# One attention unit of 128 rows for the sample rows of a body's four heads

## The chip, the cores and the metric

The kernel runs on one core of a Trainium2 chip. The metric is the device time of one launch in microseconds. Its engines are named as in the profile: PE is TensorE (PEld its weight loads), DVE is VectorE, ACT is ScalarE, POOL is GpSimd, SP is SyncE. Each runs its own list of instructions in order and waits on semaphores of the others.

## The reference, cut to what matters

One layer of an encoder is run for 256 prompt rows and 32 sample rows, 288 in all, width 2048, in float32: a gated FFN, a mixer with three groups of attention heads, a second FFN. What is computed in the mixer:

```
h = rmsnorm(x); z = h @ w_in
A: 12 query heads, 4 key heads; a learned index picks a quarter of the keys for each row; softmax over those
B: 10 query heads, 2 key heads, a window of keys, a sink logit for each head in the softmax
C: 10 heads with keys of their own, clipped relative bias, no sink
prompt rows: s = rmsnorm(q) . rmsnorm(k) * scale + bias, over the chunk's own and earlier keys
sample rows: the same over 128 cached keys and the 32 new ones (160 keys)
x = x + concat(A, B, C) @ w_out
```

## The kernel before, in words

**Big products.** All weight products are made from two parts. A weight strip of 128 output columns is loaded (`raw`), ACT writes its upper part (`w_hi`, line 1060), DVE the rest (`w_lo`, line 1371), and PE makes three matmuls of 288 columns for each of its tiles of 128 rows (lines 605 to 607). Nearly all of the program is this, strip after strip.

**Attention bodies.** Two heads are a pair: head 0 in partitions 0 to 63, head 1 in partitions 64 to 127. A body is two pairs, p=0 and p=1, so four heads. Bodies 0 to 4 hold a pair of C and a pair of B (`cb`), bodies 5 to 7 two pairs of A (`a`). The rows of a pair fall into three units: r=0, prompt rows 128 to 255 against 256 keys; r=1, prompt rows 0 to 127 against 128 keys; r=2, the 32 sample rows against 160 keys. So a body has six units, `u = 3*p + r`. Each unit goes through the same steps:

- `scores` (PE, line 692): for each head one matmul, the head's 64 partitions of `q_n` as weights (always 128 columns, padded with zeros for r=2) and its keys streamed. A float32 matmul is two instructions in the trace. `qk_done` counts units.
- `smax` (DVE, lines 1452 to 1474): per head, scale times scores plus bias into `s_buf`; the negative maximum (1460 with the mask of the index for A, 1464 else); for B two tiny operations for the sink.
- `exps` (ACT, 1117), per head, with the sum.
- `inverse` (DVE, 1482 to 1488): reciprocal of the sum, and the multiplication of both heads.
- `turn_p` (PE): transposes of `s_buf`, 1 to 4 full ones (707), or for r=2 four of 32 rows (709, 710). ACT copies them to `p_t` (1132, or 1134 and 1135).
- `out_v` (PE): values times `p_t`, two heads side by side in PSUM (725; for r=2 lines 728 and 730, eight instructions).
- After a pair's three units, ACT and DVE write the output's two parts (`out_hi` 1140, `out_lo` 1493).

**Queries.** A query strip's product is read by DVE into `z_q[p]` (line 1395), counted by `evac`. POOL's `place_q` then squares it (1899, counted by `set_sq`), and writes the queries with gain and scale to `q_n[p]` (1877, counted by `qn_rdy`). PE sums the squares over each head (`set_sums`, line 669: six matmuls of two instructions for a body's two pairs, each with 128 weight columns and 2 streamed), from which the scales of the scores are made (ACT 1103 and 1105 with a load of the square root's table, DVE 1413 and 1415). The scores of p=0 wait for `qn_rdy` of p=0 alone, those of p=1 for that of p=1. POOL also makes the key squares, stores caches, and loads each pair's bias windows (`load_bias`, 1848).

**Order.** It is written out by hand. In bodies 0 to 3 a body's steps are spread behind the four strips (kc, qc, qb, vc) of the next body: `attention` on PE, `attention_pairs` on ACT and DVE. Bodies 4 to 7 are `last_bodies`: slots v = 0 to 13, three to a body, each a piece of strip work on PE (some 30 tiles by three matmuls; from v=9 on 24 matmuls, of the output projection) and then two units' scores, the outputs of units scored two slots ago, the transposes of those scored one slot ago, and `set_sums` for the next body. The two query strips of body j+5 end with slots 3j+1 and 3j+2, and the body's first scores stand behind the piece of slot 3j+3. DVE reads `z_q[1]` (`whole(j, 1)`) in slot 3j+2, behind that slot's `smax` and one half of a `w_lo`.

Of the kernel before, what the change touches and what calls it, by code (L numbers as in the profile page):

```python
# [113 lines left out]
def encoder_step(nc, x, cak, cav, caki, cbk, cbv, cck, ccv, w_in, w_out, qk_norm, sinks, c_bias, t5_bias,  # L114
# [17 lines left out]
    with ctx:  # L132
# [38 lines left out]
        mean_hd2 = sb("mean_hd2", [P, 2])  # L171
        eps = sb("eps", [P, 1])
        qk_cols = sb("qk_cols", [P, 6])
        sink_rows = sb("sink_rows", [P, 2, 5])
        neg_sinks = sb("neg_sinks", [P, 2, 5])
        rstd = sb("rstd", [P, NT])
# [51 lines left out]
        bias_rev = [sb(f"bias_rev{s}", [P, 2, T_P]) for s in range(2)]  # L228
        idx_acc = [first_rows[:, 0:2 * P], first_rows[:, 2 * P:3 * P], sb("idx_acc2", [P, PAST + T_S])]
# [62 lines left out]
        set_sq = sem("set_squares_ready")  # L292
        key_sq = sem("key_squares_and_upper_part_ready")
# [16 lines left out]
        bias_ld = [sem("bias_loaded0"), sem("bias_loaded1")]  # L310
        bias_rdy = sem("bias_ready")
# [36 lines left out]
        NKEY = [T_P, P, PAST + T_S]  # L348
        KEY0 = [0, 0, T_P]
# [113 lines left out]
        RUN0 = 4 * 6  # L463
# [25 lines left out]

        def s_slot(U, u):  # L490

            return (U + u) % 4 if isinstance(U, int) and U >= RUN0 else u % 2

# [16 lines left out]
        def scale_col(p, r):  # L510

            return 4 * p + 2 * r if r < 2 else 8 + 2 * p
# [83 lines left out]
        def _(pe):  # L596
# [82 lines left out]
            def settled():  # L679

                pe.sem_inc(pe_passed, 1)

            def scores(U, r, b, q, kt, paired):

                if not (paired and b == 1) and not (isinstance(U, int) and U < 1):
                    pe.wait_ge(s_add, U)
                if r == 2:
                    settled()

                for c in range(2):  # L690
                    half = slice(c * HD, (c + 1) * HD)
                    mm = pe.matmul(bank_s[c][:, b * T_P:b * T_P + NKEY[r]], q[half, FULL[r]],  # L692
                                   kt[half, KEY0[r]:KEY0[r] + NKEY[r]], start=True, stop=True)
                mm.then_inc(qk_done, 1)

            def turn_p(U, r, b, slot):
                pe.wait_ge(p_rdy, U + 1)
                if not (isinstance(U, int) and U < 2):
                    pe.wait_ge(c_done, U - 1)
                m = ROWS[r]  # L700
                if r == 2:
                    settled()
                for c in range(2):
                    if r < 2:
# [3 lines left out]
                    else:  # L708
                        pe.transpose(bank_t[b][:, c * P:c * P + m], s_buf[slot][0:m, c, 0:P], ident[0:m, 0:m])
                        mm = pe.transpose(bank_t[b][0:T_S, (2 + c) * P:(2 + c) * P + m], s_buf[slot][0:m, c, P:P + T_S],  # L710
                                          ident[0:m, 0:m])
                mm.then_inc(t_done, 1)

            def out_v(U, r, pr, v):
                pe.wait_ge(c_done, U + 1)
                if r == 0 and not (isinstance(pr, int) and pr < 1):

                    pe.wait_ge(olo_rdy, pr)
                out = [bank_o[c * HD:(c + 1) * HD, TOK[r]] for c in range(2)]
                cols = [slice(c * HD, (c + 1) * HD) for c in range(2)]  # L720
                if r < 2:
                    nk = NKEY[r] // P
                    for kc in range(nk):
                        for c in range(2):
                            mm = pe.matmul(out[c], v[:, kc, cols[c]], p_t[r][:, c * nk + kc, :], start=(kc == 0), stop=(kc == nk - 1))  # L725
                else:
                    for c in range(2):
                        pe.matmul(out[c], v[:, 2, cols[c]], p_t[r][:, c, 0:T_S], start=True, stop=False)
                    for c in range(2):
                        mm = pe.matmul(out[c], v[:, 3, cols[c]], p_t[r][:, 2 + c, 0:T_S], start=False, stop=True)  # L730
                mm.then_inc(pv_done, 1)

            def attention(body, turn, piece, sums):

                U, pr = body * 6, body * 2
                kt, v = [kt_c, kt_b], [v_c, v_b]

                def sc(u):
                    p, r = divmod(u, 3)
                    if r == 0:  # L740
                        pe.wait_ge(qn_rdy, body * 2 + (p + 1))
                        if p == 0:
                            pe.wait_ge(qk_rdy, body + (KEY_NORMS + 1))
                    if u == 2:
                        pe.wait_ge(kc_rdy, body + 1)
                    scores(U + u, r, u % 2, q_wide[p], kt[p], True)

                def tp(u):
                    turn_p(U + u, u % 3, u % 2, u % 2)

                def pv(u):
                    p, r = divmod(u, 3)
                    if u == 0:

                        pe.wait_ge(m_free, turn + 1)
                        pe.wait_ge(vc_ld, body * 16 + 16)
                    out_v(U + u, r, pr + p, v[p])
# [20 lines left out]
                tp(5)  # L778
                for u in range(3, 6):
                    pv(u)  # L780

            def last_bodies():
# [3 lines left out]
                def wo(j, s, first, last):  # L786
                    ph, ks = phase["wo"], order[first:last]
                    n, bank = strip_no(ph, j, s), wo_bank(j, s)
                    if first == 0:
# [6 lines left out]
                        else:  # L796
                            pe.wait_ge(s_add, 8 * 6)
# [35 lines left out]
                def sc(g):  # L833
                    body, u = 4 + g // 6, g % 6
                    p, r = divmod(u, 3)
                    if r == 0:
                        pe.wait_ge(qn_rdy, body * 2 + (p + 1))
                    if g == 0:
                        pe.wait_ge(qk_rdy, body + (KEY_NORMS + 1))
                    if g == 2:  # L840
                        pe.wait_ge(kc_rdy, body + 1)
                    kt = (kt_c, kt_b)[p] if body == 4 else kt_a[:, p, :]
                    scores(RUN0 + g, r, g % 2, q_wide[p], kt, True)

                def tp(g):
                    turn_p(RUN0 + g, g % 3, g % 2, s_slot(RUN0, g))

                def pv(g):
                    body, u = 4 + g // 6, g % 6
                    p, r = divmod(u, 3)  # L850
                    if g == 0:
                        pe.wait_ge(m_free, MISC_A0 + 1)
                        pe.wait_ge(vc_ld, body * 16 + 16)
                    out_v(RUN0 + g, r, body * 2 + p, (v_c, v_b)[p] if body == 4 else v_a[:, :, p * P:(p + 1) * P])

# [171 lines left out]
        def _(act):  # L1027
# [61 lines left out]
            def set_deviation(m, b, keys, pairs):  # L1089
# [12 lines left out]
                c0, c1 = NT + 4 * pairs[0], NT + 4 * pairs[-1] + 4  # L1102
                act.activation(sd[:, 0 if keys else c0:c1], misc_bank(m)[:, 0 if keys else c0:c1], ACT.Sqrt, bias=eps[:, :])
                c0, c1 = NT + 8 + 2 * pairs[0], NT + 8 + 2 * pairs[-1] + 2
                act.activation(sd[0:T_S, c0:c1], misc_bank(m)[0:T_S, c0:c1], ACT.Sqrt, bias=eps[0:T_S, :]).then_inc(m_free, 1)
# [6 lines left out]
            def exps(U, u, sink, sign=1.0):  # L1112
                b, r = u % 2, u % 3
                m, n, slot = ROWS[r], NKEY[r], s_slot(U, u)
                act.wait_ge(mx_rdy, U + u + 1)
                for c in range(2):
                    a = act.activation(s_buf[slot][0:m, c, 0:n], s_buf[slot][0:m, c, 0:n], ACT.Exp, bias=nmax[b][0:m, c:c + 1], scale=sign,  # L1117
                                       accum_out=esum[b][0:m, c:c + 1])
                if sink:
                    a = act.activation(esnk[b][0:m, :], snk[b][0:m, :], ACT.Exp)  # L1120
                a.then_inc(e_rdy, 1)

            def copy_t(U, u, turned=None):
                b, r = u % 2, u % 3
                act.wait_ge(t_done, U + (turned or u + 1))
                if not (isinstance(U, int) and U + u < 3):

                    act.wait_ge(pv_done, U + (u - 2))
# [4 lines left out]
                else:  # L1133
                    act.activation(p_t[r][:, 0:2, 0:T_S], pt[:, 0:2, 0:T_S], ACT.Copy)
                    a = act.activation(p_t[r][0:T_S, 2:4, 0:T_S], pt[0:T_S, 2:4, 0:T_S], ACT.Copy)
                a.then_inc(c_done, 1)

            def out_hi(U, p, tile):
                act.wait_ge(pv_done, U + (3 * p + 3))
                act.activation(o_hi[:, tile, :, :], two_rows(bank_o[:, 0:NT]), ACT.Copy).then_inc(ohi_rdy, 1)  # L1140
# [27 lines left out]
            def attention_pairs(body, turn, splits, tiles, sums):  # L1168

                U = body * 6  # L1170
# [866 lines left out]
```

## Time and profile before

| | us |
|---|---|
| median of 3 runs (lowest, highest) | 1932.82 (1930.53, 1934.15) |
| the profiled execution's own time | 1932.51 |
| its span, from first to last instruction | 1930.9 |
| PE busy, share of the span | 1921.0, 99% |
| DVE busy | 1169.5, 61% |
| ACT busy | 847.5, 44% |
| POOL busy | 88.4, 5% |

Busy time of PE is counted from modelled ends, so a chain of matmuls without a gap is 100%. What a matmul takes from the program is the distance between its start and the next one's start, not its own duration: the big ones last 0.29 us each and start every 0.12 us. A POOL or DVE row tells its start, its duration, and in brackets how long the engine had stood idle before it, and for whom.

### The profile page before, as it was taken

What the parts mean: (1) busy time and instruction counts of PE and PEld (TensorE: products, weight loads), DVE (VectorE), ACT (ScalarE), POOL (GpSimd) and SP (SyncE); (2) the same over time, 40 slices, a digit from 0 to 9 for tenths busy, and PEclk for the clock granted to TensorE, in tenths of its full rate; (3) what the DMA queues carried; (4) which work ended last, traced back from release to release, by engine and by line L of the source; (5) the groups of instructions that cost most, each with busy time, mean ns of one, the idle gap of its engine ahead of it and who ended that gap; (6) DMA issues with size and microseconds to landing.
All of it is one profiled execution on the core that took longest, in us unless ns stands there. A gap on an engine that the chain in (4) does not pass through costs nothing.

```text
span 1930.9 us, 41909 instructions
## 1 busy us (share of the span) xinstructions
PE 1921.0 (99%) x15805; PEld 1900.4 (98%) x15805; DVE 1169.5 (61%) x1790; ACT 847.5 (44%) x1290; POOL 88.4 (5%) x140
## 2 busy tenths in 40 slices
PE   9999999999999999999999999999999999999999
PEld 8999999999999999999998999999999999999999
DVE  7555545555455566599889866555545555455554
ACT  6443334433344345445668644443334433343332
POOL 0000000000000000023432000000000000000000
PEclk9999999999999999999999999999999999999999
DMA  7555555555555555554553455555555555555564
GB/s 267 175 182 170 184 173 184 181 171 174 193 171 182 174 172 180 185 169 150 162 162 116 137 177 181 185 175 170 183 182 182 175 171 182 190 172 175 175 195 158
DMA packets 101274, 339.96 MB, mean 176 GB/s; under 512 B 12149, under 2 KB 16293, under 8 KB 101200
## 3 DMA queue, kind: packets, MB, share of 16 engines
q1 hardware_dynamic: 95856, 329.41, 52.2%
q0 software_dynamic: 2960, 7.45, 1.4%
q10 hardware_dynamic: 2400, 2.33, 0.3%
q8 instruction: 36, 0.59, 0.1%
q14 instruction: 22, 0.18, 0.0%
HBM read 334.45 MB, written 5.28 MB: 176 GB/s over the span
## 4 chain that ended last, share of the span: by engine, by line
PE 94%; DVE 4%; ACT 1%; issue 1%; DMA 0%; SPq 0%; DVEq 0%; ACTq 0%
PE bank L605 30%; PE bank L606 30%; PE bank L607 30%; DVE w_lo L1371 1%; PE bank L692 1%; PE bank L725 1%; PE bank L707 0%; PE bank L669 0%; DMA raw<-in_w_ffn_gate 0%; DVE s_buf L1452 0%; DVE s_buf L1488 0%; ACT w_hi L1060 0%; ACT s_buf L1117 0%; PE bank L907 0%; DVE nmax L1464 0%
## 5 line engine op out<-in xcount | busy, mean ns | idle before, releaser
L605 PE MATMUL bank<-h_hi_and_lo,w_hi 128*128 128x288 f32 x3344 | 962.5, 288 | 2.4 <-DVE g_act L1395 1.2
L606 PE MATMUL bank<-h_hi_and_lo,w_hi 128*128 128x288 f32 x3344 | 957.4, 286 | 0.0
L607 PE MATMUL bank<-h_hi_and_lo,w_lo 128*128 128x288 f32 x3344 | 957.3, 286 | 0.0
L1371 DVE TENSOR_TENSOR w_lo<-raw,w_hi 128x1024 fp32r<-128x1024 f32 x634 | 729.8, 1191 | 202.0 <-ACT w_hi L1060 201.3
L1060 ACT ACTIVATE w_hi<-raw 128x1024 fp32r<-128x1024 f32 x634 | 616.3, 1019 | 288.8 <-PE bank L607 282.7
L605 PEld LDWEIGHTS bank<-h_hi_and_lo,w_hi 128*128 128x128 f32 x3344 | 632.8, 189 | 7.9 <-issue 3.6
L606 PEld LDWEIGHTS bank<-h_hi_and_lo,w_hi 128*128 128x128 f32 x3344 | 633.0, 189 | 0.2
L607 PEld LDWEIGHTS bank<-h_hi_and_lo,w_lo 128*128 128x128 f32 x3344 | 632.9, 189 | 0.0
L605 PE MATMUL bank<-gu_hi_and_lo,w_hi 128*128 128x288 f32 x1376 | 393.5, 286 | 0.0
L606 PE MATMUL bank<-gu_hi_and_lo,w_hi 128*128 128x288 f32 x1376 | 393.5, 286 | 0.0
L607 PE MATMUL bank<-gu_hi_and_lo,w_lo 128*128 128x288 f32 x1376 | 393.5, 286 | 0.0
L605 PEld LDWEIGHTS bank<-gu_hi_and_lo,w_hi 128*128 128x128 f32 x1376 | 260.1, 189 | 0.0
L606 PEld LDWEIGHTS bank<-gu_hi_and_lo,w_hi 128*128 128x128 f32 x1376 | 260.1, 189 | 0.0
L607 PEld LDWEIGHTS bank<-gu_hi_and_lo,w_lo 128*128 128x128 f32 x1376 | 260.1, 189 | 0.0
L1277 ACT ACTIVATE gu_hi_and_lo<-gu 128x288 f32 (+1 forms) x86 | 40.6, 472 | 349.4 <-DVE gu L1693 349.4
L1273 ACT ACTIVATE g_sig<-g_act 128x288 f32<-128x288 f32 x86 | 38.1, 443 | 240.9 <-DVE g_act L1395 240.9
L1733 DVE SCALAR_TENSOR_TENSOR gains_and_x<-bank,gains_and_x 128x288 f32 (+1 forms) x96 | 43.9, 458 | 155.8 <-PE bank L607 154.9
L1395 DVE TENSOR_TENSOR u_act<-bank,rstd 128x288 f32<-128x288 f32 x86 | 39.3, 457 | 122.5 <-PE bank L607 122.5
L1395 DVE TENSOR_TENSOR g_act<-bank,rstd 128x288 f32<-128x288 f32 x86 | 39.4, 458 | 74.8 <-PE bank L607 74.7
L1696 DVE TENSOR_TENSOR gu_hi_and_lo<-gu,gu_hi_and_lo 128x288 f32 (+1 forms) x86 | 39.5, 459 | 71.9 <-ACT gu_hi_and_lo L1277 71.9
L605 PE MATMUL bank<-o_hi_and_lo,w_hi 128*128 128x288 f32 x256 | 73.9, 289 | 0.0
L606 PE MATMUL bank<-o_hi_and_lo,w_hi 128*128 128x288 f32 x256 | 73.2, 286 | 0.0
(205 smaller groups left out, 985.2 us busy)
## 6 DMA issues: line engine op xcount, KB each, us to landing
raw<-in_w_ffn_gate SPq DMA_DIRECT2D x168, 512.0 KB, 4.5
raw<-in_w_ffn_up SPq DMA_DIRECT2D x168, 512.0 KB, 4.6
raw<-in_w_ffn_down SPq DMA_DIRECT2D x96, 512.0 KB, 3.8
raw<-in_w_in SPq DMA_DIRECT2D x74, 512.0 KB, 4.7
raw<-in_w_ffn_down SPq DMA_DIRECT2D x64, 384.0 KB, 4.2
raw<-in_w_out SPq DMA_DIRECT2D x32, 512.0 KB, 4.5
raw<-in_w_ffn_down SPq DMA_DIRECT2D x32, 448.0 KB, 4.4
bias_rev<-bias_vectors POOLq DMA_DIRECT2D x11, 256.0 KB, 4.8
```

The source lines that it names most:

```text
L605: pe.matmul(out, w_hi[b][:, k, :], hi, start=(k == first_k), stop=False)
L606: pe.matmul(out, w_hi[b][:, k, :], lo, start=False, stop=False)
L607: mm = pe.matmul(out, w_lo[b][:, k, :], hi, start=False, stop=(k == last_k))
L692: mm = pe.matmul(bank_s[c][:, b * T_P:b * T_P + NKEY[r]], q[half, FULL[r]], kt[half, KEY0[r]:KEY0[r] + NKEY[r]], start=True, stop=True)
L725: mm = pe.matmul(out[c], v[:, kc, cols[c]], p_t[r][:, c * nk + kc, :], start=(kc == 0), stop=(kc == nk - 1))
L1060: act.activation(w_hi[b][:, k, :], raw_tile(ph, j, s)[:, k, :], ACT.Copy).then_inc(hi_rdy, 1)
L1273: act.activation(g_sig[:, :], g_act[:, :], ACT.Silu).then_inc(sig_rdy, 1)
L1277: act.activation(gu_hi[:, j, :, :], two_rows(gu[:, :]), ACT.Copy).then_inc(guh_rdy, 1)
L1371: dve.tensor_tensor(w_lo[b][:, k, :], raw_tile(ph, j, s)[:, k, :], w_hi[b][:, k, :].bitcast(F32), ALU.subtract)\
L1395: return dve.tensor_tensor(dst, (early_bank(n) or bank_w[b])[rows, cols], rstd[rows, cols], ALU.mult)
L1696: dve.tensor_tensor(gu_lo[:, j, :, :], two_rows(gu[:, :]), gu_hi[:, j, :, :].bitcast(F32), ALU.subtract).then_inc(gul_rdy, 1)
L1733: dve.scalar_tensor_tensor(dst, src[:, 0:NT], factor, xT[:, d, :], ALU.mult, ALU.add)\
```

## The change

The sample rows of all four heads become one unit of 4 x 32 = 128 rows. A body has five units: u=0, 1 are r=0, 1 of pair 0; u=2, 3 those of pair 1; u=4 is the sample rows of both pairs. All counters go by 5 units a body.

- The queries: `q_wide[p]` keeps its 256 prompt columns. Its last 128 columns hold four blocks of 32; head c of pair p has partitions `c*64..` of block `2p+c`, the rest is zero. The scores of unit 4 are two matmuls over all 128 partitions, of pair 0 and pair 1, summed in one PSUM tile.
- POOL: each of the two steps of `place_q` is cut up. The square is one operation over 256 columns and two over 64 partitions by 32 columns; the placing one over 256 columns, and the four sample blocks follow for both pairs in a new `place_sample_q`, each with a wait on the step before. `qn_rdy` of both pairs is given only there. `place_sample_q` waits until unit 4 of the body before is scored.
- `smax`, `exps`, `inverse` of unit 4 have one half of 128 rows by 160 columns where two units had two halves each of 32 rows. The sink operations run on partitions 64 to 127.
- The transposes of unit 4 are two, with full weights. The values: the same eight matmuls of 32 columns as before for both pairs together, into two column ranges of the output bank.
- `set_sums`: still six matmuls a body, now four with pair 1 and two with pair 0 in the last bodies. One scale operation on ACT and one on DVE in place of two.
- The biases of the sample rows have a tile of their own, `bias_s`, loaded by four DMAs on POOL's queue in each body.
- `out_hi` and `out_lo`: pair 0's prompt columns after unit 1; all else after unit 4. In bodies 0 to 3 they are moved ahead of the third strip's split.
- Once: a mask copied to the other three blocks (three DVE operations), two small DVE copies of the sinks early in the program, a constant, and two POOL memsets.

```diff
-                for p in pairs:
-                    for r in range(3):
+                    for r in range(2):
                         c = NT + scale_col(p, r)
                         mm = pe.matmul(misc_bank(m)[:, c:c + 2], sq_wide[1 + p][:, FULL[r]], mean_hd2[:, :], start=True, stop=True)
+                if pairs[-1] == 1:
+                    for p in range(2):
+                        c = NT + S_COL
+                        mm = pe.matmul(misc_bank(m)[:, c:c + 2], sq_wide[1 + p][:, FULL[2]], mean_any[:, :], start=(p == 0), stop=(p == 1))
...
+                if r == 2:
+                    for p in range(2):
+                        mm = pe.matmul(bank_s[0][:, 0:NKEY[r]], q[p][:, FULL[r]], kt[p][:, KEY0[r]:KEY0[r] + NKEY[r]],
+                                       start=(p == 0), stop=(p == 1))
...
                 if r == 2:
-                    settled()
...
+                    pe.transpose(bank_t[b][:, 0:P], s_buf[slot][:, 0, 0:P], ident[:, :])
+                    mm = pe.transpose(bank_t[b][0:T_S, P:2 * P], s_buf[slot][:, 0, P:P + T_S], ident[:, :])
...
+                    for p in range(2):
+                        for kc in range(2):
+                            for c in range(2):
+                                at = T_S * (2 * p + c)
+                                mm = pe.matmul(bank_o[c * HD:(c + 1) * HD, S_OUT[p]], v[p][:, 2 + kc, cols[c]],
+                                               p_t[2][:, kc, at:at + T_S], start=(kc == 0), stop=(kc == 1))
...
 # attention, behind pieces 2 and 3
                 piece(2)
+                sc(4)
+                tp(2)
                 tp(3)
-                sc(4)
-                sc(5)
-                tp(2)
-                for u in range(3):
-                    pv(u)
+                pv(0)
+                pv(1)
                 piece(3)
                 tp(4)
                 set_sums(*sums)
-                tp(5)
-                for u in range(3, 6):
+                for u in range(2, 5):
                     pv(u)
...
 # the units of slot v
-            return (2 * v, 2 * v + 1) if 0 <= v < 12 else ()
+            return [v // 3 * UNITS + u for u in ((0, 1), (2, 3), (4,))[v % 3]] if 0 <= v < 12 else []
...
-            return [group * 6 + u for u in ((0, 1), (2,), (3, 4, 5))[part]] if v >= 2 else []
+            return [group * UNITS + u for u in ((0, 1), (), (2, 3, 4))[part]] if v >= 2 else []
...
 # POOL
+            def place_sample_q(b, gains):
+
+                if not (isinstance(b, int) and b == 0):
+                    pool.wait_ge(qk_done, b * UNITS)
+                    settled()
+                for p in range(2):
+                    for c in range(2):
+                        rows, cols = sample_place(p, c)
+                        ins = pool.tensor_scalar(q_wide[p][rows, cols], z_q[p][rows, T_P:NT], qk_cols[rows, gains[p]:gains[p] + 1], ATTN_SCALE,
+                                                 ALU.mult, ALU.mult)
+                        if c == 0:
+                            ins.then_inc(q_step, 1)
+                            pool.wait_ge(q_step, b * 8 + (7 + p))
+                            settled()
+                    ins.then_inc(qn_rdy, 1)
+                    pool.wait_ge(qn_rdy, b * 2 + (p + 1))
+                    settled()
...
+                pool.tensor_tensor(sq_wide[1 + p][:, 0:T_P], z[:, 0:T_P], z[:, 0:T_P], ALU.mult).then_inc(q_step, 1)
+                for c in range(2):
+                    pool.wait_ge(q_step, b * 8 + (3 * p + 1 + c))
+                    settled()
+                    rows, cols = sample_place(p, c)
+                    ins = pool.tensor_tensor(sq_wide[1 + p][rows, cols], z[rows, T_P:NT], z[rows, T_P:NT], ALU.mult)
+                    if c == 0:
+                        ins.then_inc(q_step, 1)
+                ins.then_inc(set_sq, 1)
...
+                if project == "a":
+                    place_q(b, 1, b * 2 + (a_ph.n0 - 10 + 2), a_squares(b, 1), 0)
+                place_sample_q(b, (4, 2) if project == "cb" else (0, 0))
+                if nxt:
+                    load_bias(nxt[1], at, 1, b)
+                    load_sample_bias(nxt, at, b)
```

## Rows read from the trace of the kernel before

**Rows 1.** The page: busy time, and the chain that ended last.
```profile
PE 1921.0 (99%) x15805; PEld 1900.4 (98%) x15805; DVE 1169.5 (61%) x1790; ACT 847.5 (44%) x1290; POOL 88.4 (5%) x140
...
PE 94%; DVE 4%; ACT 1%; issue 1%; DMA 0%; SPq 0%; DVEq 0%; ACTq 0%
```

**Rows 2.** Waits of PE, whole program: total us, times, longest us.
```profile
PE bank L709 <- DVE z_prep L1488: 1.3, 2, 1.0
PE bank L605 <- DVE g_act L1395: 1.2, 1, 1.2
PE bank L707 <- DVE z_prep L1488: 1.0, 2, 0.7
PE bank L725 <- DVE o_hi_and_lo L1493: 0.9, 2, 0.7
```

**Rows 3.** Windows, bodies 4 to 7: PE, PEld, DVE, ACT, POOL, clock, DMA share.
```profile
1003.00:1092.00 89.00, 86.51 (x793) 79.25 (x792) 78.68 (x256) 69.25 (x186) 17.58 (x24) 0.98 0.41 123
```

**Rows 4.** Timeline of PE in body 2: start us, duration us.
```profile
949.75 0.54 PE L692 MATMUL bank<-kt_c,q_n 64*128 64x160 f32 x4
950.13 0.60 PE L692 MATMUL bank<-kt_b,q_n 64*128 64x256 f32 x4
...
958.48 0.24 PE L709 MATMUL bank<-ident,s_buf 32*128 32x32 f32 x1
...
958.77 0.88 PE L725 MATMUL bank<-p_t,v_c 128*64 128x128 f32 x12
959.48 0.26 PE L728 MATMUL bank<-p_t,v_c 128*64 128x32 f32 x4
...
959.78 0.39 PE L605 MATMUL bank<-h_hi_and_lo,w_hi 128*128 128x288 f32 x1
...
966.25 1.40 PE L669 MATMUL bank<-mean_hd,z_prep 128*128 128x2 f32 x12
```

**Rows 5.** The chain that ended last, near 828 us: start, us.
```profile
827.99 0.48 PE bank L657 x2
```

**Rows 6.** Timeline of PE in bodies 4 to 7.
```profile
1019.30 0.66 PE L707 MATMUL bank<-ident,z_prep 128*128 128x128 f32 x4 [0.69 <-DVE z_prep L1488]
...
1021.24 0.44 PE L607 MATMUL bank<-h_hi_and_lo,w_lo 128*128 128x288 f32 x1
...
1026.28 0.92 PE L692 MATMUL bank<-kt_a,q_n 64*128 64x256 f32 x8
...
1046.56 0.92 PE L692 MATMUL bank<-kt_a,q_n 64*128 64x256 f32 x8
...
1065.73 0.92 PE L692 MATMUL bank<-kt_a,q_n 64*128 64x256 f32 x8
```

**Rows 7.** Groups by shape on DVE, sample units: count, total us, mean ns.
```profile
L1452 DVE SCALAR_TENSOR_TENSOR s_buf<-bank,q_scale,bias_rev 32x160 f32<-32x160 f32 x24 | 7.9, 366 | 0.8 <-PE bank L692 0.8
...
L1488 DVE TENSOR_SCALAR s_buf<-s_buf,einv 32x160 f32<-32x160 f32 x24 | 6.6, 312 | 0.4
...
L1460 DVE CUSTOM_DVE_ANT_0 s_buf<-s_buf,a_mask 32x160 f32<-32x160 f32 x6 | 1.7, 310 | 0.1
```

**Rows 8.** Timeline of DVE in bodies 4 to 7.
```profile
1023.13 0.46 DVE L1395 TENSOR_TENSOR z_q<-bank,rstd 128x288 f32<-128x288 f32 x1
...
1044.47 0.44 DVE L1395 TENSOR_TENSOR z_q<-bank,rstd 128x288 f32<-128x288 f32 x1
...
1046.44 1.20 DVE L1371 TENSOR_TENSOR w_lo<-raw,w_hi 128x1024 fp32r<-128x1024 f32 x1
...
1064.75 0.44 DVE L1395 TENSOR_TENSOR z_q<-bank,rstd 128x288 f32<-128x288 f32 x1
```

**Rows 9.** Timeline of POOL in bodies 4 to 7.
```profile
1018.34 0.50 POOL L1877 TENSOR_SCALAR q_n<-z_q,qk_cols 128x288 f32<-128x288 f32 x1 [0.31 <-POOL z_prep L1899]
...
1045.10 0.73 POOL L1899 TENSOR_TENSOR z_prep<-z_q 128x288 f32<-128x288 f32 x1 [0.79 <-DVE z_q L1395]
1046.14 1.89 POOL L1877 TENSOR_SCALAR q_n<-z_q,qk_cols 128x288 f32<-128x288 f32 x1 [0.31 <-POOL z_prep L1899]
```

More of the change, by code:

```diff
@@ L510, in scale_col, with scale_cols @@
         def scale_col(p, r):
[L512 removed]
+            return 4 * p + 2 * r
+        def scale_cols(pairs):
+            return 4 * pairs[0], (S_COL + 2 if pairs[-1] == 1 else 4)
         @block.sync
@@ L696, in turn_p, with scores @@
[L696 to L700, printed above, removed]
+            def scores(U, u, q, kt):
+                b, r = u % 2, ROWS_OF[u]
+                if b == 0 and not (isinstance(U, int) and U + u < 1):
+                    pe.wait_ge(s_add, U + u)
+                if r == 2:
+                    for p in range(2):
+                        mm = pe.matmul(bank_s[0][:, 0:NKEY[r]], q[p][:, FULL[r]], kt[p][:, KEY0[r]:KEY0[r] + NKEY[r]],
+                                       start=(p == 0), stop=(p == 1))
+                else:
+                    p = PAIR_OF[u]
+                    for c in range(2):
+                        half = slice(c * HD, (c + 1) * HD)
+                        mm = pe.matmul(bank_s[c][:, b * T_P:b * T_P + NKEY[r]], q[p][half, FULL[r]],
+                                       kt[p][half, KEY0[r]:KEY0[r] + NKEY[r]], start=True, stop=True)
+                mm.then_inc(qk_done, 1)
@@ L701, in turn_p @@
+            def turn_p(U, u, slot):
+                b, r = u % 2, ROWS_OF[u]
+                pe.wait_ge(p_rdy, U + (u + 1))
+                if not (isinstance(U, int) and U + u < 2):
+                    pe.wait_ge(c_done, U + (0, 0, 1, 2, 3)[u])
                 if r == 2:
-                    settled()
-                for c in range(2):
-                    if r < 2:
+                    pe.transpose(bank_t[b][:, 0:P], s_buf[slot][:, 0, 0:P], ident[:, :])
+                    mm = pe.transpose(bank_t[b][0:T_S, P:2 * P], s_buf[slot][:, 0, P:P + T_S], ident[:, :])
+                else:
+                    for c in range(2):
@@ L1101, in set_deviation @@
                         act.wait_ge(kinv_rdy, 5)
[L1102 to L1105, printed above, removed]
+                c0, c1 = (NT + c for c in scale_cols(pairs))
+                act.activation(sd[:, 0 if keys else c0:c1], misc_bank(m)[:, 0 if keys else c0:c1], ACT.Sqrt, bias=eps[:, :]).then_inc(m_free, 1)
             def place_v(m, v, cols):
@@ L1112, in exps, with copy_t @@
             def exps(U, u, sink, sign=1.0):
[L1113 to L1120, printed above, removed]
-                a.then_inc(e_rdy, 1)
[L1123 to L1128, printed above, removed]
+                b, r = u % 2, ROWS_OF[u]
+                n, slot = NKEY[r], s_slot(U, u)
+                act.wait_ge(mx_rdy, U + (u + 1))
+                for c in range(1 if r == 2 else 2):
+                    a = act.activation(s_buf[slot][:, c, 0:n], s_buf[slot][:, c, 0:n], ACT.Exp, bias=nmax[b][:, c:c + 1], scale=sign,
+                                       accum_out=esum[b][:, c:c + 1])
+                if sink and r == 2:
+                    a = act.activation(esnk[b][HD:P, 0:1], snk[b][HD:P, 0:1], ACT.Exp)
+                elif sink:
+                    a = act.activation(esnk[b][:, :], snk[b][:, :], ACT.Exp)
+                a.then_inc(e_rdy, 1)
+            def copy_t(U, u):
+                b, r = u % 2, ROWS_OF[u]
+                act.wait_ge(t_done, U + (u + 1))
+                before = (-2, -1, 1, 2, 0)[u]
+                if not (isinstance(U, int) and U + before < 1):
+                    act.wait_ge(pv_done, U + before)
                 pt = bank_t[b][:, :].rearrange("p (t c) -> p t c", t=4)
@@ L1483, in inverse @@
+                slot = s_slot(body * UNITS, u)
+                heads = slice(0, 1 if r == 2 else 2)
+                dve.wait_ge(e_rdy, body * UNITS + (u + 1))
+                if kind == "cb" and p != 0:
+                    rows = slice(HD, P) if r == 2 else slice(0, P)
+                    dve.tensor_tensor(esum[b][rows, heads], esum[b][rows, heads], esnk[b][rows, heads], ALU.add).then_inc(sum_sunk, 1)
                     dve.wait_ge(sum_sunk, body * 3 + (r + 1))
-                dve.reciprocal(einv[b][0:m, :], esum[b][0:m, :]).then_inc(r_rdy, 1)
@@ L1495, in attention_pairs @@
             def attention_pairs(body, splits, reads, tiles, sums, late):
                 for j in range(4):
-                    if j < 3:
-                        smax("cb", body, 2 * j)
-                        smax("cb", body, 2 * j + 1)
-                        reads[j]()
-                        inverse("cb", body, 2 * j)
-                        inverse("cb", body, 2 * j + 1)
-                    else:
-                        out_lo(body, 0, tiles[0])
-                        reads[j]()
+                    units = ((0, 1), (2, 3), (4,), ())[j]
@@ L1507, in attention_pairs @@
+                    for u in units:
+                        smax("cb", body, u)
+                    reads[j]()
+                    for u in units:
+                        inverse("cb", body, u)
+                    if j == 2:
+                        out_lo(body, 0, tiles)
+                    if j == 3:
                         set_inverses(*sums)
@@ L1510, in attention_pairs @@
                         top_keys(*late[j])
-                out_lo(body, 1, tiles[1])
+                out_lo(body, 1, tiles)
             def last_bodies():
@@ L1532, in last_bodies @@
                     j, k = divmod(v, 3)
-                    g0, g1 = run_scored(v)
+                    units = [unit(g) for g in run_scored(v)]
                     if k == 0 and j:
                         scales(MISC_A0 + 2 * j - 1, 0, j + 4)
-                    smax(*unit(g0))
                     if k == 1 and j:
                         scales(MISC_A0 + 2 * j, 1, j + 4)
-                    smax(*unit(g1))
+                    for at in units:
+                        smax(*at)
                     if k < 2 and j:
-                        out_lo(j + 3, k, run_tile(j + 3, k))
+                        out_lo(j + 3, k, [run_tile(j + 3, p) for p in range(2)])
                     if k == 2 and 0 < j < 3:
@@ L1560, in last_bodies @@
                 for p in range(2):
-                    out_lo(7, p, run_tile(7, p))
+                    out_lo(7, p, [run_tile(7, q) for q in range(2)])
             def prep_items(step):
@@ L1650, in place_others @@
                                        -1.0, None, ALU.mult))
+                for c in range(2):
+                    rows = slice(HD + c * T_S, HD + (c + 1) * T_S)
+                    link(dve.tensor_copy(neg_sinks_s[rows, :], neg_sinks[rows, c, :]))
             for i in range(len(FIRST)):
```

286 lines of the change are left out of this document (159 added, 127 removed).

## The prediction

> **What bounds the kernel now.** I read the page first: PE is busy 99% of the span and holds 94% of the chain that ended last [rows 1], so only PE's own instructions, or gaps in them, can move the time. Then PE's waits: all of them in attention are short, 1.3 and 1.0 us for the inverses' probabilities and 0.9 for the lower part of an output [rows 2]; bodies 0 to 3 have only the 0.7 us wait of the first. The windows then show where a new gap can come from: in bodies 4 to 7 DVE is busy 78.7 of 89 us and the mean clock is 0.98, not 1.00 [rows 3]. The timelines of PE, DVE and POOL give the prices and the slack.
>
> **What PE loses.** I price by distances between starts.
> - Scores. A sample unit takes 949.75 to 950.13, 0.38 us [rows 4]; two a body are 0.76. The new unit is two full matmuls of 160 columns. A full float32 matmul of 288 columns advances the chain 0.48 us [rows 5], 1.67 ns a column, so 0.27 each, 0.53, and 0.1 to get in: 0.63. Saved 0.13.
> - Transposes. A sample unit takes 958.48 to 958.77, 0.29 us; two are 0.58. The new unit has two with full weights. Twelve instructions of `set_sums`, which are nothing but weight loads, take 1.33 us, 0.11 each [rows 4]; two are 0.22. Saved 0.36.
> - Values. The same instructions. A sample unit takes 959.48 to 959.78, 0.30 us, of which some 0.12 is the step to the next kind of matmul [rows 4]; that step is paid once, not twice. Saved 0.12.
> - `set_sums` keeps twelve instructions a body. With one unit less there is about one change of kind less in a body; I take 0.06.
>
> Sum 0.67 us a body, 8 bodies: 5.4 us off PE's stream. Bounds: 3.2 (0.4 a body, were the new scores and transposes as dear as those of two pairs of 64 partitions) and 6.6.
>
> A rule that speaks against this: the Trainium skill, "TensorE: Matmul & The Clock Gate", Part 3, says that a weight load overlaps running matmuls only when its row group differs. By it, full-height matmuls would show their loads, three of 0.11 us more in the new scores, 0.33 a body, 2.6 in all, and the time would be 1933.1. This trace speaks against it: the 0.48 us of two full instructions [rows 5] is all streaming.
>
> **Waits that go.** The first body's 0.7 us wait of line 725: pair 0's `out_lo` now stands before a strip's split on DVE, not after it. The 1.0 us wait of line 709 and some 0.4 at the very end of the run: the last slot's softmax is one unit of one half, not two of two. Of a sample unit DVE has 2 x 0.37 for scale and bias, 2 x 0.31 for the maxima and 2 x 0.31 for the product [rows 7]; the new one has one of each instead of four. Together 2.1 us. The 0.7 us wait at 1019.30 [rows 6] stays: there PE waits for pair 1's inverses, and DVE has pair 1's two prompt units (256 and 128 keys) in that slot instead of a sample and a 256 key unit, some 0.2 us more work, and PE is earlier; what PE saves in that slot it waits.
>
> **Waits that come.** POOL's chain to `qn_rdy` is the one that I find late. Before, the first scores of a body needed pair 0's queries alone, placed one slot earlier. Now they need `z_q[1]` read, squared and placed, and two sample blocks placed. From the read's end: 0.2 to start; the square of 256 columns 0.65 (0.73 for 288 [rows 9]); two small squares; the 0.31 to the next step and 0.45 for the placing (0.50 for 288); 0.3; two small placings. No row has a POOL operation of 64 x 32. I bound it by zero and by the 0.50 of the 288 column one, and take 0.16 with 0.17 of waiting between two; four are 1.3. This gives 3.2 us. Then `w_lo`: POOL's placing takes 0.50 at 1018.34 and 1.89 at 1046.14, where DVE's `w_lo` of 1.20 us starts 0.30 behind it [rows 8, 9]. In slots 5 and 8 DVE goes from the read over one short inverse to a `w_lo`, 0.5 us behind the read, so the square is caught: 1.2 more, less what overlaps. I take 4.2 us from the read's end to the scores at all three places.
>
> The Trainium skill, "GPSIMD Engine Reference", Key points, says the same in general: GpSimd shares its SBUF interfaces with VectorE and contends with instructions of two SBUF inputs, as `w_lo` is. If it did not hold for squares too, the waits below would be 3 x 1.2 us less where they are that long, and the time 1928.1.
>
> What stands against these 4.2 us, from the end of the read to the scores, is today 2.7 us (1023.59 to 1026.28), 1.65 (1044.91 to 1046.56) and 0.54 (1065.19 to 1065.73) [rows 6, 8]. The change moves both ends. DVE reads earlier: over the two slots before, a sample `smax` of 1.2 us, a sample inverse of 0.8 to 1.0 and half a sample `smax` go (from [rows 7], four and two of them), and an inverse of 128 keys comes in front, 0.6, with 0.3 of waiting for ACT: 1.8 us (1.6 at the first). PE comes earlier by what it saves in those slots: 0.2, 0.4 and 0.4. So there are 4.1, 3.05 and 1.95 us, and PE waits 0.1, 1.2 and 2.2: 3.5 us.
>
> In bodies 0 to 3 the scores have a whole strip of slack. But `set_sums` wants pair 1's squares, and `z_q[1]` is read just before DVE's two `w_lo` of the third strip. By my order of events they are ready 0 to 0.5 us after PE comes: 0.25 each, 1.0 in all. Sum of new waits: 4.5 us, bounds 0 and 11.
>
> **The rest.** The two early DVE copies of the sinks lie on the path to PE's 1.2 us wait for `g_act` [rows 2]: 0.3. The four bias DMAs a body, some 2.5 us of POOL's issue, fall after the placing; the next thing that POOL owes is the next body's key squares, and in bodies 0 to 3 it has about 5 us there: nothing; if that cover were gone, up to 1 us a body in `set_sums`. The mask's copies, 0.6 us of DVE once, are in body 1, where PE has no late wait: nothing.
>
> **The clock.** At 1021.24 the big matmuls last 0.44 and start every 0.24 us instead of 0.12 [rows 6]: the lower of the two clocks (1.2 instead of 2.4 GHz), after a stretch of small matmuls and gaps, for some 14 matmuls, 1.65 us. The stage with the 2.2 us wait looks much like it. One more fall has perhaps 4 in 10, a second less: 0.7 us.
>
> **Sum**, against the profiled execution's 1932.5: -5.4 -2.1 +4.5 +0.3 +0.7 = -2.0, so 1930.5 us. The median of the runs shown is 1932.8, 0.3 more; I leave that.
>
> **Rivals.**
> 1. *The waits do not come.* POOL's small steps are near nothing, or the square escapes `w_lo`. For it: POOL is busy only 17.6 of 89 us [rows 3]. Against it: 0.54 us of slack at 1065. 1932.5 - 7.5 + 0.3 = 1925.3; with a third of the waits 1926.8. Chance 0.33.
> 2. *The chain of the small POOL steps is long, slower than before.* Place: the same four placings and squares. If a small operation costs the 0.50 of the wide one, four in the chain add 1.4 us: waits of 1.5, 2.6 and 3.6, 7.7 in all; in bodies 0 to 3 two of them add 0.7 each to 0.25, 3.8; and two falls of the clock, 3.3. 1932.5 - 7.5 + 0.3 + 14.8 = 1940.1. It decides once new waits and falls pass 11 us. Chance 0.13.
> 3. *The full-height loads show*, as the row-group rule above says: two more us on PE's stream. Place: unit 4's scores. By rows its bound is the 0.38 us of today's unit twice and 0.1 more, no gain and a loss of 0.1 a body: 1930.5 + 1.8 = 1932.3, by 0.33 a body 1933.1. Chance 0.07.
>
> The forecast's mechanism, a gain on PE of which more than half is given back in waits for POOL, has 0.47: its own range is 1928.5 to 1934.
>
> A measurement of this kernel can tell about 0.2%, 3.9 us, from no change: faster is under 1928.9, slower over 1936.7. Rival 1 lies under it, and 0.05 of the forecast's mass; rival 2 mostly above, 0.12. So faster 0.36, same 0.52, slower 0.12. The range leaves one tenth on either side: 1925 to 1937.
>
> **What would show it.** Right: PE's instructions at lines of the transposes and scores fewer by 2 to 4 a body; the distance taken by small matmuls in bodies 0 to 3 down by 0.5 to 0.7 a body; in PE's waits, a line for the scores waiting on POOL's placing, of about 1 us in slot 6 and 2 in slot 9, none or little in slot 3; POOL's squares stretched by a `w_lo`; no wait of line 725 in the first body and none of 1 us near 1085. Wrong: no wait on POOL in bodies 5 to 7 (rival 1), or one longer than 3 us (rival 2); new scores of over 0.8 us (rival 3); a second low clock stretch of several us would put the time up to 3 us over mine with the steps all right.

## The result and the profile after

| | before | changed |
|---|---|---|
| median (lowest to highest) of 20 runs each, us | 1932.80 (1930.45 to 1935.93) | 1936.49 (1931.80 to 1941.37) |
| the profiled execution's own time, us | 1932.51 | 1940.21 |
| its span, us | 1930.9 | 1938.6 |
| its mean granted TensorE clock | 0.999 | 0.995 |

The ratio is 1.0019, 95% interval [1.0013, 1.0026]: slower by 3.7 us by the medians, where 2.0 faster was forecast. The profiled execution of the changed kernel is itself 3.7 us above its median, so its low clock is more than the usual run's. The page's lines that answer to [rows 1], instructions and the chain:

```profile
PE 1923.6 (99%) x15725; PEld 1905.7 (98%) x15725; DVE 1153.1 (59%) x1714; ACT 835.3 (43%) x1223; POOL 122.5 (6%) x238
...
PE 92%; DVE 4%; issue 1%; POOL 1%; DMA 1%; ACT 0%; POOLq 0%; SPq 0%; DVEq 0%; ACTq 0%
```

PE has 80 instructions fewer, ten a body. POOL has 98 operations more and is now in the chain. PE's waits after, whole program, beside [rows 2]:

```profile
PE bank L714 <- POOL q_n L1957: 5.9, 3, 2.4
PE bank L623 <- DVE g_act L1425: 1.9, 1, 1.9
PE bank L936 <- DVE gu_hi_and_lo L1652: 1.7, 1, 1.7
PE bank L623 <- DVE w_lo L1675: 1.5, 2, 1.3
PE bank L682 <- POOL z_prep L1990: 0.7, 2, 0.4
```

All attention waits of before (L709 1.3, L707 1.0, L725 0.9) are gone, and three of the first scores of bodies 5 to 7 on POOL's last placing have come. Here they are in PE's timeline, with the parts of slot 3 and slot 9 (the number in brackets is the wait before the row):

```profile
1025.86 0.29 PE L625 MATMUL bank<-h_hi_and_lo,w_lo 128*128 128x288 f32 x1
1028.30 1.57 PE L714 MATMUL bank<-kt_a,q_n 64*128 64x256 f32 x8 [2.16 <-POOL q_n L1957]
...
1031.85 0.59 PE L623 MATMUL bank<-h_hi_and_lo,w_hi 128*128 128x288 f32 x1
1032.23 0.45 PE L624 MATMUL bank<-h_hi_and_lo,w_hi 128*128 128x288 f32 x1
1032.47 0.45 PE L625 MATMUL bank<-h_hi_and_lo,w_lo 128*128 128x288 f32 x1
...
1052.31 0.92 PE L714 MATMUL bank<-kt_a,q_n 64*128 64x256 f32 x8 [1.29 <-POOL q_n L1957]
...
1064.96 0.71 PE L708 MATMUL bank<-kt_a,q_n 128*128 128x160 f32 x4
1065.60 0.88 PE L747 MATMUL bank<-p_t,v_a 128*64 128x128 f32 x12
...
1073.11 1.65 PE L714 MATMUL bank<-kt_a,q_n 64*128 64x256 f32 x8 [2.44 <-POOL q_n L1957]
```

Two things stand in it. The waits are 2.16, 1.29 and 2.44 us. And the scores behind the first and the third last 1.57 and 1.65 where those behind the second last 0.92: PE is at its lower clock there, as the big matmuls show that start every 0.24 us behind 1031.85. The windows (PE, PEld, DVE, ACT, POOL, then the granted clock and the DMA share) say how much, and the last answers to [rows 3]:

```profile
1028.00:1035.00 7.00, 6.70 (x31) 6.25 (x32) 4.62 (x17) 4.15 (x13) 4.35 (x9) 0.53 0.26 64
...
1072.00:1079.50 7.50, 6.39 (x29) 5.93 (x30) 4.22 (x17) 3.25 (x13) 3.95 (x9) 0.55 0.29 81
...
48.00:52.00 4.00, 3.62 (x17) 3.63 (x17) 2.78 (x6) 2.80 (x4) 0.00 (x0) 0.60 0.64 211
...
1003.00:1100.00 97.00, 91.07 (x796) 85.64 (x797) 69.88 (x210) 65.27 (x155) 35.73 (x69) 0.93 0.41 123
```

Before's profile has one low stretch, 1021.0 to 1024.3 [rows 6]; this one has four (near 49, 971, 1029 and 1073 us), 20 us together by the trace's record of the clock. How slow a run of the changed kernel is follows its mean clock: the 20 runs have a span of 1931.05 on average at 0.999 (4 runs), 1933.55 at 0.997 (4), 1936.4 at 0.996 (8) and 1938.97 at 0.995 (3); the last one has 1932.2 at 0.998. Runs of before at 0.999 have 1931.3 (19 of the 46 runs that stood beside the experiments), at 0.998 1932.6 (10) and at 0.997 1934.0 (5). So at one mean clock, as far as three digits of it tell, the two kernels are within 0.5 us of each other, and nearly all of the 3.7 us goes with the clock; e4 tests that by an edit.

What PE waits for in slot 3 is in POOL's and DVE's rows, beside [rows 8, 9]:

```profile
1023.35 0.46 DVE L1425 TENSOR_TENSOR z_q<-bank,rstd 128x288 f32<-128x288 f32 x1
...
1024.00 0.61 POOL L1985 TENSOR_TENSOR z_prep<-z_q 128x256 f32<-128x256 f32 x1 [1.35 <-DVE z_q L1425]
...
1024.79 0.23 POOL L1990 TENSOR_TENSOR z_prep<-z_q 64x32 f32<-64x32 f32 x1 [0.18 <-POOL z_prep L1985]
1025.08 1.22 DVE L1401 TENSOR_TENSOR w_lo<-raw,w_hi 128x1024 fp32r<-128x1024 f32 x1
1025.20 1.19 POOL L1990 TENSOR_TENSOR z_prep<-z_q 64x32 f32<-64x32 f32 x1 [0.18 <-POOL z_prep L1990]
...
1026.69 0.48 POOL L1945 TENSOR_SCALAR q_n<-z_q,qk_cols 128x256 f32<-128x256 f32 x1 [0.30 <-POOL z_prep L1990]
1027.47 0.28 POOL L1957 TENSOR_SCALAR q_n<-z_q,qk_cols 64x32 f32<-64x32 f32 x1 [0.30 <-POOL q_n L1945]
1027.96 0.29 POOL L1957 TENSOR_SCALAR q_n<-z_q,qk_cols 64x32 f32<-64x32 f32 x1 [0.20 <-POOL q_n L1957]
```

From the read's end, 1023.81, to the scores' release at 1028.3 it is 4.5 us, and one square of 64 x 32, 0.23 us by itself (1024.79), takes 1.19 with `w_lo` beside it (1025.20).

### The profile page after: what moved, and what is told of

Same layout as the page of the kernel before. It is cut to its first block, busy times and chain, and to the rows that moved or that the text cites. A ratio compares the mean times of both kernels' runs of the same rounds, so it can differ in the third digit from the quotient of the medians.

```text
span 1938.6 us, 41859 instructions
## 1 busy us (share of the span) xinstructions
PE 1923.6 (99%) x15725; PEld 1905.7 (98%) x15725; DVE 1153.1 (59%) x1714; ACT 835.3 (43%) x1223; POOL 122.5 (6%) x238
## 4 chain that ended last, share of the span: by engine, by line
PE 92%; DVE 4%; issue 1%; POOL 1%; DMA 1%; ACT 0%; POOLq 0%; SPq 0%; DVEq 0%; ACTq 0%
PE bank L623 30%; PE bank L624 30%; PE bank L625 30%; DVE w_lo L1401 1%; PE bank L714 1%; DMA bias_rev<-in_c_rel_bias 1%; POOL z_prep L1990 0%; DMA raw<-in_w_ffn_gate 0%; PE bank L747 0%; PE bank L731 0%; DVE p_t L1642 0%; DMA bias_rev<-bias_vectors 0%; POOL z_prep L1985 0%; DVE top L1640 0%; PE bank L927 0%
```

## The experiments

Each was timed in five rounds beside before. On the chip of e1 to e4 before had 1933.02 us (27 runs), on that of e5 and e6 1933.64 (19 runs). The changed kernel was not timed again there, so a run is compared with its 1936.49 (ratio 1.0019 [1.0013, 1.0026]) by way of the ratios to before.

**e1.** Is the wait all in `qn_rdy`'s new place? The prompt queries get it back, and the sample blocks a semaphore of their own, `qs_rdy`, for which only unit 4's scores and DVE's next write of `z_q` wait (POOL's own steps are renumbered):

```diff
-                ... ATTN_SCALE, ALU.mult, ALU.mult).then_inc(q_step, 1)
-                pool.wait_ge(q_step, b * 8 + (3 * p + 3))
+                ... ATTN_SCALE, ALU.mult, ALU.mult).then_inc(qn_rdy, 1)
+                pool.wait_ge(qn_rdy, b * 2 + (p + 1))
...
-                    ins.then_inc(qn_rdy, 1)
-                    pool.wait_ge(qn_rdy, b * 2 + (p + 1))
+                    ins.then_inc(qs_rdy, 1)
+                    pool.wait_ge(qs_rdy, b * 2 + (p + 1))
...
                    if u == 4:
                        pe.wait_ge(kc_rdy, body + 1)
+                        pe.wait_ge(qs_rdy, body * 2 + 2)
```

> The changed kernel with one thing mended: the prompt queries are released by their own semaphore as soon as they are placed, and only unit 4's scores (and the overwriting of z_q) wait for the sample blocks. Theory: the changed kernel's loss is the 5.9 us in which PE waits for POOL's chain of query steps at the first scores of bodies 5 to 7, and the low clock that follows these waits. Then the three waits vanish, at most one or two falls of the clock stay, and the time is 1926 to 1929, under both kernels. Rival: the five-unit layout itself costs (full-height matmuls, more POOL and DMA work), and the waits only show where it surfaces; then they move to set_sums or to unit 4, and the time stays at 1934 to 1937.

Measured: 1929.40 us (1928.00 to 1933.21, 11 runs), ratio 0.9986 [0.9977, 0.9995]. Its waits and two stages:

```profile
PE bank L624 <- DVE g_act L1429: 1.9, 1, 1.9
PE bank L748 <- DVE o_hi_and_lo L1531: 1.8, 2, 1.0
PE bank L940 <- DVE gu_hi_and_lo L1656: 1.7, 1, 1.7
PE bank L624 <- DVE w_lo L1679: 1.3, 3, 0.6
PE bank L709 <- DVE z_prep L1487: 0.9, 1, 0.9
```

```profile
1018.00:1040.00 22.00, 22.00 (x206) 20.98 (x205) 18.98 (x62) 18.28 (x43) 11.16 (x20) 1.00 0.42 126
...
1060.00:1085.00 25.00, 22.18 (x215) 20.12 (x215) 16.03 (x54) 15.12 (x41) 5.97 (x12) 1.00 0.42 139
```

The time is 0.4 above the range expected, and its interval lies under that of the changed kernel. No wait on POOL's placing is left and the clock is full in both stages, with the same small POOL steps on the same engine. But 2.7 us of waits stand in slots 11 and 12 (lines 748 and 709), where the changed kernel has none: PE now comes there earlier than DVE, so part of what the first waits cost is only moved. The books close all the same: by PE's waits in the two profiles, 8.7 us here against 7.3 before, and 4.4 us less of instructions (worked out below), this kernel should be 3.0 us shorter at the same clock, and runs at a mean clock of 1.0 have spans of 1926.5 (4 runs) against before's 1929.5 (6 runs in the same series).

**e2.** Is the gate by itself enough to lose the time, without the new unit? Before, with the first scores of bodies 5 to 7 made to wait for pair 1's queries too:

```diff
-                        pe.wait_ge(qn_rdy, body * 2 + (p + 1))
+                        pe.wait_ge(qn_rdy, body * 2 + (p + 1 if body == 4 else 2))
```

> The kernel before with six units and all its work as it was, but in bodies 5 to 7 the first scores also wait until pair 1's queries are placed. Theory: this gate alone makes the loss. From the rows of before, pair 1's queries are ready at 1025.2, 1048.0 and 1068.3 and PE comes at 1026.3, 1046.6 and 1065.7: waits of 0, 1.5 and 2.6 us, 4.1 in all, and one to three more falls of the clock of 1.7 us each: 1938 to 1942. Rival: such waits are taken back by the slack of the later slots; then it stays within 1.5 us of before.

Measured: 1938.14 us (1936.26 to 1942.42, 5 runs), ratio 1.0040 [1.0026, 1.0054]. PE's waits on the gate, the rows around slot 3 (compare [rows 6, 8]), and the scores of slots 6 and 9 with the windows behind them:

```profile
PE bank L692 <- POOL q_n L1877: 4.7, 3, 2.6
```

```profile
1019.65 0.65 PE L707 MATMUL bank<-ident,z_prep 128*128 128x128 f32 x4 [0.69 <-DVE z_prep L1488]
...
1023.49 0.46 DVE L1395 TENSOR_TENSOR z_q<-bank,rstd 128x288 f32<-128x288 f32 x1
...
1025.66 0.92 PE L692 MATMUL bank<-kt_a,q_n 64*128 64x256 f32 x8 [0.63 <-POOL q_n L1877]
...
1047.46 0.92 PE L692 MATMUL bank<-kt_a,q_n 64*128 64x256 f32 x8 [1.46 <-POOL q_n L1877]
...
1070.93 0.92 PE L692 MATMUL bank<-kt_a,q_n 64*128 64x256 f32 x8 [2.57 <-POOL q_n L1877]
```

```profile
1049.00:1054.00 5.00, 5.00 (x30) 4.92 (x30) 4.48 (x18) 3.83 (x13) 0.00 (x0) 0.66 0.08 32
1072.00:1079.50 7.50, 7.50 (x58) 6.76 (x56) 5.63 (x21) 5.59 (x16) 0.00 (x0) 0.77 0.27 80
```

The 4.7 us is near the 4.1 expected, and the time is at the lower edge of the range; with five runs it is known less well than the others (5.1 us over before by the medians, 7.7 by the ratio). So the gate alone, without the new unit, is enough for the loss. The rows tell more. This execution has no low stretch at 1021, and PE reached its scores at 1025.66 - 0.63 = 1025.03, 1.08 us behind the read's end at 1023.95. In the trace that I forecast from it was 2.7 (1023.59 to 1026.28). The 1.6 us between are the low clock's 1.65. The wait of 0.69 us that stands before the low stretch in before's trace [rows 6] is here too, and no low stretch follows it: that stretch comes in some executions and not in others. And the 2.57 us wait of slot 9 has a low stretch of 3.4 us behind it, half as long as the changed kernel's behind 2.44.

**e3.** What do the two early copies of the sinks cost?

```diff
-                for c in range(2):
-                    rows = slice(HD + c * T_S, HD + (c + 1) * T_S)
-                    link(dve.tensor_copy(neg_sinks_s[rows, :], neg_sinks[rows, c, :]))
...
+                    for c in range(2):
+                        rows = slice(HD + c * T_S, HD + (c + 1) * T_S)
+                        link(dve.tensor_copy(neg_sinks_s[rows, :], neg_sinks[rows, c, :]))
                    body(0)
```

> The changed kernel with the two small copies of the sinks moved on DVE from the early path (before the first gated product) to the beginning of the mixer's first strips. Theory: they are 0.3 to 0.7 us of the time, all of it in PE's wait for g_act near 48 us (1.9 us in the changed kernel, 1.2 before): 1935.5 to 1936.2. Rival: that longer wait is what makes the clock fall at 50 us in the changed kernel's profile; then 2 us or more: 1934 to 1934.5.

Measured: 1934.77 us (1932.67 to 1939.48, 11 runs), ratio 1.0014 [1.0005, 1.0023]. The wait for `g_act` is 1.4 us and not 1.9, so the copies put 0.5 us into it. The medians are 1.7 us apart, the ratios 0.0005, which is 1.0 us, and their intervals overlap, so it is not shown that the time fell at all. The time hit neither of the two ranges expected; e5 asks for the rest once more.

**e4.** What are the low stretches worth? The changed kernel with matmuls of 288 columns into a free bank ahead of the first scores, their product thrown away; they fill the three waits:

```diff
                 for v in range(14):
                     piece(v)
+                    if v in FILL:            # {3: 18, 6: 10, 9: 20}
+                        pe.wait_ge(s_add, (4 + v // 3) * UNITS)
+                        ...
+                        for _ in range(FILL[v]):
+                            pe.matmul(bank_s[0] ..., w_hi[b][:, k, :], in_pairs(h_hi[:, 0, :, :]), start=True, stop=True)
```

> The changed kernel, and on PE in the slots 3, 6 and 9 of bodies 4 to 7, before the first scores, 18, 10 and 20 more full matmuls of 288 columns (2.2, 1.2 and 2.4 us) into a bank that the scores then overwrite. They change nothing that is computed. Theory: the waits of 5.9 us are filled, so they cost the same, but the clock no longer falls behind them: the mean clock is 0.998 or 0.999 and the time 1931 to 1934, some 3 to 5 us under the changed kernel. Rival: the falls do not come from the waits; then the time is the changed kernel's or up to 1 us over it.

Measured: 1932.13 us (1929.77 to 1933.62, 11 runs), ratio 0.9997 [0.9988, 1.0006]. The stages of slots 3, 6 and 9:

```profile
1018.00:1040.00 22.00, 21.96 (x203) 20.69 (x203) 17.45 (x57) 16.57 (x39) 11.03 (x20) 1.00 0.41 126
1040.00:1060.00 20.00, 19.88 (x186) 18.97 (x186) 15.33 (x52) 15.35 (x37) 8.63 (x19) 1.00 0.49 137
1060.00:1085.00 25.00, 24.98 (x234) 23.47 (x229) 17.97 (x58) 18.22 (x45) 7.31 (x14) 1.00 0.39 120
```

The clock is full in all three. Work that does nothing makes the kernel 4.4 us faster, and the interval of its ratio lies clear of the changed kernel's. The scores start no earlier for it: in this profile PE still reaches them only when POOL is through. The 48 throwaway matmuls take 5.8 us where the waits took 5.9. So 4.4 us of the changed kernel's median are the clock, or somewhat more, since in this profile PE's other waits are 2.0 us longer.

**e6.** Does each low stretch belong to the wait in front of it? As e4, with slot 3 alone filled (`FILL = {3: 18}`):

> The changed kernel with the 18 matmuls of e4 in slot 3 alone (their product is thrown away); the waits of slots 6 and 9 stay as they are. It asks whether each low clock stretch belongs to the wait just before it. Theory: yes. The stretch near 1029 to 1036 us goes, the one near 1073 to 1080 stays, so 1.5 to 3 of e4's 4.4 us: 1933.5 to 1935 us, and in PE's waits 1.3 and 2.4 us for POOL's placing in slots 6 and 9 with the 2.2 gone. Rival: a fall anywhere needs all the gaps together, and one stage filled keeps the clock up everywhere: 1932 to 1933.

Measured: 1933.52 us (1930.57 to 1936.50, 11 runs), ratio 1.0002 [0.9993, 1.0011]: 3.0 of e4's 4.4 us by the medians. Its interval lies under the changed kernel's, but it overlaps e4's, so the times do not settle the share; the profile does better. The two waits left, and the stages:

```profile
1045.27 0.92 PE L714 MATMUL bank<-kt_a,q_n 64*128 64x256 f32 x8 [1.35 <-POOL q_n L1965]
...
1066.07 0.92 PE L714 MATMUL bank<-kt_a,q_n 64*128 64x256 f32 x8 [2.45 <-POOL q_n L1965]
```

```profile
1018.00:1040.00 22.00, 22.00 (x205) 20.95 (x205) 17.41 (x58) 17.11 (x41) 10.32 (x19) 1.00 0.41 125
1040.00:1060.00 20.00, 18.65 (x177) 17.56 (x177) 15.32 (x51) 15.48 (x35) 9.44 (x18) 1.00 0.48 137
1060.00:1085.00 25.00, 22.55 (x183) 21.40 (x181) 16.15 (x55) 16.25 (x41) 6.35 (x13) 0.86 0.38 117
```

The stretch behind slot 3 is gone, that behind slot 9 is there (0.86), and behind the 1.35 us wait of slot 6 there is none, as in the changed kernel: each stretch goes with the wait before it, and the shorter one did not bring it in either profile. (In e2's it did: 1.46 us of waiting in slot 6, and 3.4 us at the lower clock near 1050.)

**e5.** Both repairs, e1's and e3's:

> The changed kernel with the repair of e1 (prompt queries released by a semaphore of their own) and with the two copies of the sinks behind the strips' first work, as in e3. Theory: the waits of slots 3, 6 and 9 and the falls of the clock behind them are gone already by the first edit, so the second adds only its own part: 0.5 us of PE's wait for g_act (1.9 to 1.4 us, as e3's trace shows), and the fall of the clock near 50 us where it would come. 1927.7 to 1929.2 us, 0.2 to 1.7 under e1's 1929.4. Rival: e3's 1.7 us were chance in the number of clock falls in slots 3 to 9, so nothing is left here: 1929.4 to 1930.5.

Measured: 1928.44 us (1927.30 to 1930.49, 9 runs), ratio 0.9976 [0.9966, 0.9986], the fastest of all, below both kernels. That the second repair adds to the first is not shown: the interval overlaps e1's [0.9977, 0.9995], and runs at a mean clock of 1.0 have spans of 1926.4 (e5, 6 runs) and 1926.5 (e1, 4 runs). The profile has PE waiting 1.4 us for `g_act` instead of 1.9, and 2.2 instead of 1.3 for a later `w_lo` (line 1679). Nor is the low stretch near 49 us theirs: e1's and e4's profiles have the copies and the wait of 1.9 us, and the clock is full from 40 to 60 us. So 0.5 us of wait is what the copies are shown to cost; the rest of e3's difference stays open, chance in the clock among it.

## Why the prediction was wrong

The median lies at the far edge of the 1925 to 1937 stated, and outside the 1928.5 to 1934 of the forecast's own mechanism, on the slow side. Two steps failed: the slack read off for slot 3, so that 2.16 us of waiting came where 0.1 was forecast, and the clock. The forecast had -5.4 for PE's stream, -2.1 for waits gone, +4.5 for new waits, +0.3 for the copies and +0.7 for the clock. By those steps:

- **PE's stream: right in kind, 1.0 us too large.** In bodies 0 to 3 the three stages of small matmuls that the change touches are 1.58, 2.10 and 2.71 us longer than their strips need, against 1.63, 2.53 and 2.78 before (all worked out from PE's starts, stages without a wait): 0.55 a body, not 0.67, so 4.4 in all if bodies 4 to 7 save the same. The new scores, 1064.96 to 1065.60, take 0.64 us against the 0.63 of the forecast. The sign given for this step was miscounted: scores and transposes together have 10 instructions a body less (4 and 6), not 2 to 4.
- **Waits that go: right, and more.** L709, L707 and L725 had 3.2 us together and are gone, the 0.7 us at 1019.30 too, which I had left standing. In e1 2.7 us of waits come in slots 11 and 12 once nothing else holds PE up.
- **POOL's chain: right.** 4.2 us forecast from read to scores, 4.5 in slot 3. The small placing is 0.28 with 0.20 between two (I had taken 0.16 and 0.17), the small square 0.23, and one of them is caught by `w_lo`. The Trainium skill, "GPSIMD Engine Reference", Key points, has the rule that GpSimd contends with VectorE's two-input instructions; the trace agrees, for squares too, at 1.19 against 0.23 us.
- **The slack against that chain: the step that failed, at slot 3.** Forecast 0.1, 1.2 and 2.2 us of waiting, measured 2.16, 1.29 and 2.44. In slots 6 and 9 the sum held. In slot 3 I read 2.7 us of slack off before's trace [rows 6, 8] and added what the change moves. But in that trace PE ran that very strip at the lower clock, 1.65 us late, as the prediction itself says under "The clock": the slack was borrowed from a low stretch that this one execution happened to have. e2, the same kernel up to that point and with the same waits, shows the slack without it, 1.08 us; the changed kernel's trace has none there either. With 1.6 less, the forecast's own sum gives 1.7 of wait at slot 3; the rest is 0.3 in POOL's chain and 0.2 in what moves.
- **Other new waits.** `set_sums` 0.7 (forecast 1.0), the copies 0.5 to 0.7 in the wait for `g_act` (forecast 0.3), and 0.8 more for `w_lo` of a later phase (1.5 against 0.7), which I did not have. That last one is not shown to be the change's: in e2, with the old units, it is 1.9. In all PE's waits went from 7.3 to 12.3 us.
- **The clock: mis-sized, the other large miss.** The forecast had 0.7 us on top of what before loses. The steps above leave 3.1 of the measured 3.7 us for it (-4.4 for the stream and +5.0 for the waits are +0.6). Another estimate is 4.1: the runs of the changed kernel have a mean clock of 0.9968 and before's, in the series of e1 to e4, 0.9989, and 0.0021 of some 1930 us is 4.1. e4's 4.4 us is more than the first because before has low stretches too, and e4 almost none. I gave one further low stretch 4 chances in 10. In the profile slots 3 and 9 each have one of twice the length of before's. Slot 3's was out of the forecast because its wait was: the first miss fed the second, and e6 puts the filling of that stage alone at about 3 us.

So stream and waits come to about nothing, and the runs at one clock say the same (1931.05 against 1931.3). Rival 2's place was right, a chain of small POOL steps and falls of the clock, but its cause was not: no small step cost 0.50 by itself. Rival 3 did not come: four full-height instructions of 160 columns take 0.54 us (line 708 in body 2, 958.86 to 959.40, below), against the 0.48 for two of 288 [rows 5]. By the rule of the Trainium skill, "TensorE: Matmul & The Clock Gate", Part 3, that a load overlaps only where its row group differs, they would have taken 0.33 more; the trace does not agree. (The same Part also lets a load be pulled ahead when it goes to the background weight buffer; that would leave nothing to show.)

```profile
958.86 0.43 PE L708 MATMUL bank<-kt_c,q_n 128*128 128x160 f32 x2
959.13 0.43 PE L708 MATMUL bank<-kt_b,q_n 128*128 128x160 f32 x2
959.40 0.82 PE L731 MATMUL bank<-ident,s_buf 128*128 128x128 f32 x6
```

## What to carry to other kernels

Before slack is read off one trace, ask whether that stage ran at the full clock; a second profile in which the stage is undisturbed gives the slack that counts. Price a new wait of PE amid small matmuls at its length and, if it is some 2 us long, at some one and a half times as much again at most for the clock: low stretches of 3.4 and 6.8 us stood behind such waits, and half of a stretch is lost, 1.7 or 3.4 us by estimate. And when several small results are merged behind one semaphore, ask who needs only the first: releasing the prompt queries apart turned a loss of 0.2% into a gain of 0.14%, with all the extra POOL work still there.

## What the runs showed of the hardware

- Waits of 2.16 and 2.44 us followed by a stage of small matmuls had low stretches of about 7 us behind them (clock 0.53 and 0.55 in the windows). One of 2.57 (e2) had 3.4 us, one of 1.46 (e2) also 3.4 us, and waits of 1.29 and 1.35 us had none.
- The same kernel with the same wait of 0.69 us had a low stretch of 3.4 us behind it in before's profile and none in e2's: the length of a wait does not settle by itself whether the clock falls.
- Throwaway matmuls in those waits kept the clock full (1.00 in all three stages) and made the kernel 4.4 us faster.
- A POOL operation on 64 x 32 elements takes 0.23 to 0.29 us, about half of one of 128 x 256 (0.48 to 0.61), so cutting one into three is no saving, and the short one is held up by a `w_lo` of 1.22 us for nearly as long as that takes (1.19 against 0.23 us); the wide one took 1.89 against 0.50 [rows 9].
